# Conformer convolution end and final norm rebuilt in a four-layer hybrid trunk kernel

**Trace summary.** One profiled execution on the slowest core, in us unless ns is written; L12 is line 12 of the kernel. 1 busy time (PEld: TensorE's weight loads), 2 busy tenths in 40 slices (PEclk: granted clock), 3 DMA queues, 4 the chain that ended last, 5 costly groups with the idle time before them and its releaser, 6 DMA issues.

```text
span 1587.5 us, 32514 instructions
## 1 busy us (share of the span) xinstructions
PE 1532.7 (97%) x10364; PEld 1487.7 (94%) x10364; DVE 804.0 (51%) x1782; ACT 732.1 (46%) x1397; POOL 1081.6 (68%) x1037
## 2 busy tenths in 40 slices
PE   5999999999999999998999999999899999999997
PEld 5999999998999999886999999999788888999997
DVE  3365555106545413996555521576667776555412
ACT  5555444345444435555544433557534424444332
POOL 4557888774777678973777777666645655777674
PEclk9999999999999999999999999999999999999999
DMA  5434445443444655311556545544411224444453
GB/s 194 132 112 148 145 158 163 137 142 105 153 152 148 166 147 165 98 63 58 163 157 155 153 128 150 182 140 133 134 49 72 61 89 168 160 145 145 126 153 104
DMA packets 87679, 212.49 MB, mean 134 GB/s; under 512 B 25425, under 2 KB 33137, under 8 KB 87473
## 3 DMA queue, kind: packets, MB, share of 16 engines
q1 hardware_dynamic: 87600, 211.49, 43.5%
HBM read 201.80 MB, written 9.66 MB: 133 GB/s over the span
## 4 chain that ended last, share of the span: by engine, by line
PE 90%; DVE 5%; ACT 2%; issue 1%; DMA 1%; POOL 0%; DVEq 0%; SPq 0%; ACTq 0%; POOLq 0%
PE bank L854 26%; PE bank L855 25%; PE bank L856 25%; PE bank L1209 2%; PE bank L1077 2%; PE bank L1231 1%; PE bank L1220 1%; DVE ssq L1843 1%; DVE bank L2092 1%; PE bank L1269 1%; PE bank L1123 1%; ACT Gh L1388 0%; DMA fst<-in_d_st 0%; PE bank L1299 0%; DMA raw<-in_a_in 0%
## 5 line engine op out<-in xcount | busy, mean ns | idle before, releaser
L589 POOL TENSOR_TENSOR wlo<-raw,whi 128x512 fp32r<-128x512 f32 (+3 forms) x400 | 461.8, 1155 | 400.4 <-ACT whi L1353 368.1
L854 PE MATMUL bank<-Gh,whi 128*128 128x320 f32 x1928 | 604.5, 314 | 20.8 <-DVE Gl L1833 17.6
L856 PE MATMUL bank<-Gh,wlo 128*128 128x320 f32 x1928 | 596.8, 310 | 0.0
L855 PE MATMUL bank<-Gl,whi 128*128 128x320 f32 x1928 | 596.5, 309 | 0.0
L591 POOL TENSOR_TENSOR wlo<-raw,whi 128x512 fp32r<-128x512 f32 (+2 forms) x400 | 480.2, 1200 | 0.0
L1353 ACT ACTIVATE whi<-raw 128x1024 fp32r<-128x1024 f32 (+3 forms) x400 | 374.7, 954 | 50.7 <-PE bank L856 40.1
L854 PEld LDWEIGHTS bank<-Gh,whi 128*128 128x128 f32 x1928 | 362.8, 188 | 25.5 <-issue 16.3
L855 PEld LDWEIGHTS bank<-Gl,whi 128*128 128x128 f32 x1928 | 363.0, 188 | 1.5
L856 PEld LDWEIGHTS bank<-Gh,wlo 128*128 128x128 f32 x1928 | 362.8, 188 | 0.0
L854 PE MATMUL bank<-Hh,whi 128*128 128x320 f32 x912 | 285.7, 313 | 6.8 <-DVE Hl L2033 2.4
L855 PE MATMUL bank<-Hl,whi 128*128 128x320 f32 x912 | 282.9, 310 | 0.0
(11 more groups left out here) (349 smaller groups left out, 1813.8 us busy)
## 6 DMA issues: line engine op xcount, KB each, us to landing
raw<-in_f_up SPq DMA_DIRECT2D x176, 512.0 KB, 3.4
raw<-in_f_down SPq DMA_DIRECT2D x64, 384.0 KB, 3.2
raw<-in_f_down SPq DMA_DIRECT2D x64, 320.0 KB, 3.2
raw<-in_c_pw SPq DMA_DIRECT2D x24, 512.0 KB, 3.7
raw<-in_a_in SPq DMA_DIRECT2D x16, 512.0 KB, 3.6
raw<-in_d_qk SPq DMA_DIRECT2D x16, 512.0 KB, 3.8
raw<-in_d_vg SPq DMA_DIRECT2D x16, 512.0 KB, 3.6
raw<-in_a_out SPq DMA_DIRECT2D x8, 512.0 KB, 3.5
```

Of the source, the lines that this page charges most:

```text
L589: pool.tensor_tensor(wlo[k][:, 0:half], raw[k][:, 0:half], whi[k][:, 0:half].bitcast(F32), ALU.subtract).then_inc(half_ready, 1)
L854: nc.tensor.matmul(dst, wh, h, start=start and n == 0, stop=False)
L855: nc.tensor.matmul(dst, wh, lo, start=False, stop=False)
L856: ins = nc.tensor.matmul(dst, wl, h, start=False, stop=stop and end and n == len(tiles) - 1)
```

**Old kernel.**

| what | us |
|---|---|
| median time | 1587.34 |
| profiled execution, time / span | 1589.2 / 1587.5 |
| busy: PE / POOL / DVE / ACT | 1532.7 / 1081.6 / 804.0 / 732.1 |
| last unit of `c_pw1` done | 706.1 |
| last tile's convolution complete on DVE (L2105 ends) | 721.38 |
| last sum of squares on PE ends; root on ACT starts | 729.02; 729.48 |
| reciprocal of the layer norm, DVE L1848 | 730.04 to 732.20 |
| last product of the kernel ends on PE | 1576.00 |

**Task.**

```python
def conformer_conv(h, buf, w_pw1, b_pw1, w_dw, b_dw, ln_g, ln_b, w_pw2, b_pw2):
    a, gt = jnp.split(h @ w_pw1 + b_pw1, 2, axis=-1)
    z = a * jax.nn.sigmoid(gt)
    z, new_buf = causal_dwconv(z, buf, w_dw)            # width 31, per channel
    z = jax.nn.silu(layernorm(z + b_dw, ln_g, ln_b))    # over 1024 channels
    return z @ w_pw2 + b_pw2, new_buf
...
    x = rmsnorm(x, p['norm_final_g'])                   # x * rsqrt(mean(x*x) + EPS) * g
```

**Modification.** The taps of the last two tiles are shared out anew: tile 6 gets 9 on TensorE and 17 on VectorE (before 7 and 19), tile 7 gets 10 on TensorE, 8 on ScalarE with GpSimd, and 13 on VectorE (before 14, 0 and 17). VectorE takes in GpSimd's sum for tile 7 with one more add. The squares of the layer norm have four buffers instead of two. The root's function table is called for ahead of the squares, and the high part of the third unit of `c_pw2` is made there too. The first three output tiles of `c_pw2` are made together, channel tile by channel tile, in three banks. GpSimd makes the low parts of the first units of `c_pw2` after the convolution has been read. The final norm sums the squares into one column per 128 tokens, takes root and reciprocal of 128x3, and spreads the result over 128 partitions by three matmuls with the identity. Its table is called for one output tile ahead.

```diff
--- before.py
+++ after.py
@@ -37,8 +37,8 @@
 SLOTS = 4
 ARENA = 10976
 CONVW = 31
-PETAPS = (7, 7, 7, 7, 7, 7, 7, 14)
-ACTTAPS = (5, 5, 5, 5, 5, 5, 5, 0)
+PETAPS = (7, 7, 7, 7, 7, 7, 9, 10)
+ACTTAPS = (5, 5, 5, 5, 5, 5, 5, 8)
 DVETAPS = tuple(CONVW - p - a for p, a in zip(PETAPS, ACTTAPS))
 POOLW = (2, 4, 8, 16)
 CHUNK = 64
@@ -242,6 +242,7 @@
         vx_ready, sdec_ready, sx_done, ss_ready = sem("vx_ready"), sem("sdec_ready"), sem("sx_done"), sem("ss_ready")
         vn_ready, ws_done, su_done, s_ready = sem("vn_ready"), sem("ws_done"), sem("su_done"), sem("s_ready")
         o_done, osq_ready, osum_done, osd_ready = sem("o_done"), sem("osq_ready"), sem("osum_done"), sem("osd_ready")
+        end_std, end_inverse, end_spread = sem("end_std"), sem("end_inverse"), sem("end_spread")
         y_ready, y_stored, fout, stored = sem("y_ready"), sem("y_stored"), sem("fout"), sem("stored")
 
         def col(name, i=0):
@@ -266,6 +267,10 @@
 
         def blocks(ap):
             return ap.rearrange("p (b t) -> p b t", t=DEC)
+
+        def product_slots(m):
+
+            return [prod[m % 2][j] for j in ((0, 1, 2, 3, 4) if m < KT - 1 else (0, 1, 2, 3, 4, 6, 7, 8))]
 
         def overlapped(z):
 
@@ -310,8 +315,9 @@
         zpad = M[:, KT * NT:KT * NT + KT * CW]
         diag = [M[:, 7296 + i * 14 * P:7296 + (i + 1) * 14 * P] for i in range(2)]
         taken = [stat, mixb[2]]
+        csq = [sq[0], sq[1], tmb[0], tmb[1]]
         zrep = [Hh_spare[:, 0:40 * 38], Hl_spare[:, 0:40 * 38]]
-        prod = [[a[:, 40 * 38 + NT * j:40 * 38 + NT * (j + 1)] for j in range(6)] for a in (Hh_spare, Hl_spare)]
+        prod = [[a[:, 40 * 38 + NT * j:40 * 38 + NT * (j + 1)] for j in range(9)] for a in (Hh_spare, Hl_spare)]
 
 
         room = [[M, 0, ARENA], [Hh_spare, 0, spare], [Hl_spare, 0, spare]]
@@ -608,8 +614,8 @@
 
             def product_pairs(m):
 
-                p = prod[m % 2]
-                for j in (0, 2):
+                p = product_slots(m)
+                for j in range(0, ACTTAPS[m] - 1, 2):
                     pool.wait_ge(prod_ready, 5 * m + j + 2)
                     pool.tensor_tensor(p[j], p[j], p[j + 1], ALU.add).then_inc(prod_sums, 1)
 
@@ -623,6 +629,14 @@
                     pool.wait_ge(prod_added, m - 1)
                 pool.wait_ge(prod_sums, 4 * m + 3)
                 pool.tensor_tensor(p[5], p[4], p[2], ALU.add).then_inc(prod_sums, 1)
+
+            def last_product_sum():
+
+                p, m = product_slots(KT - 1), KT - 1
+                for n, (o, a, b) in enumerate(((0, 0, 2), (4, 4, 6), (1, 0, 4))):
+                    pool.wait_ge(prod_sums, 4 * m + (2, 4, 6)[n])
+                    pool.tensor_tensor(p[o], p[a], p[b], ALU.add).then_inc(prod_sums, 1)
+                pool.wait_ge(conv_read, KT)
 
             def add_products(m):
 
@@ -789,8 +803,11 @@
                             conv_units(m + 2)
                         if m + 1 < KT:
                             product_sum(m)
+                        if m == KT - 1:
+                            product_pairs(m)
                         if m >= 1:
                             add_products(m - 1)
+                    last_product_sum()
                     continue
                 if name == "f_up" and l == 0:
                     for b in range(n // 4):
@@ -1080,7 +1097,7 @@
 
                 def conv_mean(m):
 
-                    if ACTTAPS[m]:
+                    if m < KT - 1:
                         pe.wait_ge(prod_added, m + 1)
                     else:
                         pe.wait_ge(conv_read, m + 1)
@@ -1099,11 +1116,18 @@
                     conv_mean(m)
                 for m in range(KT):
                     pe.wait_ge(csq_ready, m + 1)
-                    ins = nc.tensor.matmul(acc[3][:, 0:NT], ones[:, :], sq[m % 2][:, 0:NT], start=m == 0, stop=m == KT - 1)
+                    ins = nc.tensor.matmul(acc[3][:, 0:NT], ones[:, :], csq[m % 4][:, 0:NT], start=m == 0, stop=m == KT - 1)
                     ins.then_inc(csq_read, 1)
                 pe.wait_ge(z_ready, KT)
                 fill(32)
-                out_phase("c_pw2", 2, lambda m: range(KT))
+                u0, h0 = START["c_pw2", 2], htile(2, False)
+                for kt in range(KT):
+                    for m in range(3):
+                        unit(u0 + m, m, Hh, Hl, acc[m][:, 0:NT], (kt,), start=kt == 0, ready=(h_ready, h0),
+                             end=kt == KT - 1, skip=kt)
+                for m in range(3, KT):
+                    pe.wait_ge(evac, u0 + m - 2)
+                    unit(u0 + m, m % 4, Hh, Hl, acc[m % 4][:, 0:NT], range(KT))
                 ffn(2)
 
             if layers > 3:
@@ -1337,9 +1361,18 @@
                     unit(u0 + m, m % 4, Hh, Hl, d_out_banks[m][:, 0:NT], range(KT))
                 ffn(3)
             pe.wait_ge(ssq_ready, KT * NORMS + KT - 1)
-            nc.tensor.matmul(stat[:, 0:NT], ones[:, :], ssq[:, :], start=True, stop=False)
+            firsts = (0, P, NT - P)
+            for i, a in enumerate(firsts):
+                nc.tensor.matmul(stat[:, i:i + 1], ssq[:, a:a + P], ones[:, 0:1], start=i == 0, stop=False)
             pe.wait_ge(sq_ready, KT * (NORMS + 1))
-            nc.tensor.matmul(stat[:, 0:NT], ones[:, :], sq[1][:, 0:NT], start=False, stop=True).then_inc(stat_done, 1)
+            for i, a in enumerate(firsts):
+                ins = nc.tensor.matmul(stat[:, i:i + 1], sq[1][:, a:a + P], ones[:, 0:1], start=False, stop=i == 2)
+            ins.then_inc(stat_done, 1)
+            pe.wait_ge(end_inverse, 1)
+            for i, (a, z) in enumerate(((0, P), (P, 2 * P), (2 * P, NT))):
+                ins = nc.tensor.matmul(mixb[0][:, a:z], R[:, i:i + 1].to_broadcast([P, P]), ident[:, a - firsts[i]:z - firsts[i]],
+                                       start=True, stop=True)
+            ins.then_inc(end_spread, 1)
 
 
 
@@ -1426,12 +1459,14 @@
                     if not last:
                         history(j + 2, i)
 
-            def down_body(l, b):
+            def down_body(l, b, last=False):
                 u0 = START["f_down", l]
                 for i in range(2):
                     for q in range(4):
                         ahead(u0, b, 4 * i + q, 0, 8)
                     residual(2 * l + 2, b * 2 + i, i, evac, b * 8 + (u0 + 4 * i + 4))
+                    if last and i == 0:
+                        nc.scalar.activation(spare1[:, 0:1], eps[:, 0:1], ACT.Sqrt)
                     if l == 0 and 2 * b + i >= 2:
                         if 2 * b + i == KT - 2:
                             act.wait_ge(p_turned, 1)
@@ -1463,7 +1498,7 @@
                     return
                 with act.Fori(1, 3) as b:
                     down_body(l, b)
-                down_body(l, 3)
+                down_body(l, 3, l == layers - 1)
 
             def out_phase(name, l, more=2):
 
@@ -1593,13 +1628,15 @@
                         act.wait_ge(prod_sums, 4 * (m - 1))
                     for j in range(ACTTAPS[m]):
                         k = DVETAPS[m] + j
-                        nc.scalar.activation(blocks(prod[m % 2][j]), windows(m % 2, k), ACT.Copy,
+                        nc.scalar.activation(blocks(product_slots(m)[j]), windows(m % 2, k), ACT.Copy,
                                              scale=col("c_dw", m * CONVW + k)).then_inc(prod_ready, 1)
+                split_hi(START["c_pw2", 2] + 2, 16 * (START["c_pw2", 2] // 4 + 1), 2, UNIT)
+                nc.scalar.activation(spare1[:, 0:1], eps[:, 0:1], ACT.Sqrt)
                 for m in range(KT):
                     act.wait_ge(centred, m + 1)
-                    if m >= 2:
-                        act.wait_ge(csq_read, m - 1)
-                    nc.scalar.activation(sq[m % 2][:, 0:NT], tile_of(Z3, m), ACT.Square).then_inc(csq_ready, 1)
+                    if m >= 4:
+                        act.wait_ge(csq_read, m - 3)
+                    nc.scalar.activation(csq[m % 4][:, 0:NT], tile_of(Z3, m), ACT.Square).then_inc(csq_ready, 1)
                 act.wait_ge(csq_read, KT)
                 nc.scalar.activation(sd[:, :], acc[3][:, 0:NT], ACT.Sqrt, scale=1.0 / D, bias=eps[:, 0:1]).then_inc(ln_std, 1)
                 nc.scalar.activation(sq[0][:, 0:1], eps[:, 0:1], ACT.Silu)
@@ -1610,7 +1647,7 @@
                     nc.scalar.activation(hbuf[m % 2][:, :], tmp[m % 2][:, :], ACT.Silu,
                                          scale=col("c_lg", m), bias=col("c_lb", m)).then_inc(h_mid, 1)
                     hidden_hi(h0 + m, m, m % 2)
-                out_phase("c_pw2", 2)
+                out_phase("c_pw2", 2, 3)
                 ffn(2)
 
             if layers > 3:
@@ -1811,7 +1848,8 @@
                 out_phase("d_out", 3, 4)
                 act.wait_ge(stored, 16 * GDN_STORED)
                 ffn(3)
-            std(stat_done, NORMS + 1, std_ready)
+            act.wait_ge(stat_done, NORMS + 1)
```

(18 more changed lines are left out.)

**Outcome.** The kernel needs nearly the same time, 0.32% less.

The kernel after takes 1584.38 us (median of 18 runs, 1581.18 to 1588.04) against 1590.07 us before (median of 18, 1585.64 to 1592.64). The ratio is 0.9968, with a 95% interval of 0.9962 to 0.9975: faster by 5.7 us, where 12 us had been forecast. The profiled span went from 1587.5 to 1582.9 us.

What follows compares the result with a forecast made beforehand. TensorE bounds the kernel, but at the two changed places a chain over VectorE, ScalarE and TensorE decides. 1587.3 - 9.8 (convolution layer) - 2.0 (final norm) = 1575.5 us, range 1572.5 to 1579.5.

Steps and rivals of the forecast that it cites:

- The convolution's taps: Convolution's end: six fewer VectorE taps on tiles 6 and 7 give 2.8 us, one more add takes 0.5; 2.2 counted.
- Squares and root: Before `c_pw2`: four buffers cut the sum of squares from 5.62 to about 4.5 us, gaining 1.1; early root table 0.4.
- Three tiles together: `c_pw2`: TensorE runs through eight tiles in 28.2 us, in place of 34.3 to the last output tile; 6.1 gained.
- One reading: `c_pw2` before the change: TensorE waited for each pair `Hh`, `Hl`, its clock then granted at 0.53 for 7 us.
- The final norm: Kernel's end, square to first multiplication: small matmul rounds, root and reciprocal take about 2.1 us, not 4.1; 2.0 gained.
- The slower side: Clock falls to 0.53 throughout `c_pw2`: 28.2 us become 51, time about 1598 us; chance of slower 0.02.

**Why the forecast had the direction right and the size twice too large.**

**The main cause.** The forecast was 1575.5 us (1572.5 to 1579.5), 12 us less than 1587.3; measured were 5.7 us less, ratio 0.9968 (0.9962 to 0.9975). The largest part of what was missing is 3.4 us behind the output of the convolution layer, the second pointwise product. Three output tiles that end together hand VectorE a backlog. GpSimd's operations on the next weights then fall on VectorE's two steps with both operands in SBUF (the low part `Gl` of the next layer's input, and the running sum of squares) and stretch them to as much as 1.6 or 1.7 us in place of 0.5. A tile of the residual took up to 4.27 us and 3.13 on average, where it takes 2.05 undisturbed and TensorE makes one in 3.52, so the backlog was still there at the eighth tile. The next layer's first unit waited 1.9 us for VectorE. With GpSimd's operations cut to 8 columns there (the rest of those low weights left out), all else alike, the reciprocal behind the layer came 3.39 us earlier and the ratio was 0.9948 (0.9934 to 0.9961). With GpSimd as it was and only VectorE's sum cut to 8 columns in seven of the eight tiles (the rest of that sum left out) it came 2.45 us earlier, and the ratio was 0.9941 (0.9927 to 0.9955).

By these runs a VectorE step with both operands in SBUF waits for GpSimd's operation: a sum of only 8 columns took 1.27 us beside GpSimd and 0.16 us without it, and the add with a PSUM operand stayed at 0.54. The Trainium skill, page SBUF — State Buffer, section "SBUF: two separate sides", says that a VectorE operation with two SBUF inputs and a GpSimd operation that reads SBUF take one shared port pair as an exclusive lock: whichever starts first has it for the whole instruction, and the other is blocked. By that rule the trace agrees.

Of the rest of the 6.3 us that were missing, the clock's fall in the sum of squares took 1.7 in the profiled execution, and the final norm 0.8. With the 3.4 that is 5.9 us. The profiled execution also has 0.9 us behind the last multiplication that the forecast did not have, and a long untouched stretch that is 0.85 us longer.

**The convolution's taps: right.** Six taps fewer for VectorE less one more add were forecast at 2.2 us. Measured 2.23: from the last unit's eviction to the end of the convolution 13.05 us in place of 15.28.

**Squares and root: the size was missed, by the clock.** It was said that four buffers let the sum of squares run through in 4.5 us, 1.1 gained, and that the early table gives 0.4 more. In the kernel after the sum took 6.3 us, as the granted clock was at 0.50, the 1.2 GHz level, from about 721 to 724.5 us, after TensorE had idled 0.5 and 1.1 us. That fall took both gains: the stretch from the convolution's end to the first product of the layer's output became 0.15 us longer (13.35 in place of 13.20). In two other traces with the same instructions up to there the clock stayed at 1.00, the sum took 4.6 us and the stretch 11.7, so the mechanism gives the 1.5 us of the forecast, and the fall takes 1.7. What decides whether it comes stays open: in the kernel before TensorE idled 1.6 and 1.2 us there, longer than after, and the clock was 1.00. The Trainium skill, page TensorE: Matmul & The Clock Gate, section "Part 1: The HAM clock gate (the "warmup" mystery)", puts a lightly used TensorE at 1.2 GHz and a busy one at 2.4; the two levels are those of the trace.

**Three tiles together: right for TensorE, wrong for the layer.** The forecast had TensorE make the eight output tiles without a gap in 28.2 us; measured were 28.26, with the clock at 1.00. The step that failed is the next one, the 6.1 us taken as gain of the whole layer. It priced the stretch by TensorE alone and left out that each tile needs VectorE, ScalarE and VectorE again before the next layer can read it. Made one after the other again, the tiles needed 39.37 us from the first product to the reciprocal behind the layer, together with a free VectorE 33.11, so 6.3 us are to be had. The kernel needed 36.50 and so got 2.9 of them. About half of the 6.3 is the clock: one after the other it was granted at 0.57 on average over 8 us, an estimated loss of 3.4 us. One reading was off without changing the sum: before the change TensorE waited for five of the eight channel tiles of its input, 2.3 us in all, and not for each.

**The final norm: mis-sized.** The forecast put 2.1 us in place of 4.1 between the last square and the first multiplication; it is 2.9, so 1.2 gained and not 2.0. Spreading the three columns took 1.46 us on a TensorE that was below its full clock (0.60 between 1574 and 1576 us). In the run with spare matmuls ahead of the squares, where the clock stood at 0.92 during the spreading, it took 0.90. With the old norm alone put back the kernel took 1585.07 us, ratio 0.9975 (0.9964 to 0.9987), and the first multiplication came 5.2 us behind the last product, as before, against 4.0 with the columns.

**The slower side: it did not come.** It would have needed half the clock through all of the layer's output; the clock there was 1.00. Its sum also had a slip: at the 0.53 that it names, 28.2 us become 53.2 and not 51, and the time about 1600 us.

**Left open.** Behind the last multiplication the span went on for 3.2 to 3.5 us in the traces of all variants with the new convolution end, in the one of the kernel before for 2.5. Putting the old norm back did not change it. Its cause wasn't found. Open too is what the low clock behind the two waits for `Gl` costs the whole kernel. In the trace of the old norm the same waits met the full clock, and TensorE's first ten products behind the last wait started within 2.0 us in place of 3.5.

**What to carry to other kernels.**

When a reordering makes one engine finish several tiles at once, price the chain that consumes a tile on the other engines too, and compare it with the producer's time per tile; a consumer that kept pace with room to spare has to work off the backlog. Look in that chain for VectorE operations with two SBUF operands, and for what GpSimd runs at that moment: each may wait for nearly all of GpSimd's operation. Where TensorE works in short bursts between waits, read its clock from more than one trace before a gain or a loss there is explained.

**What the runs showed of the hardware.**

- A VectorE add of 128x8 took 1.27 us while GpSimd's 128x512 operation ran, and 0.16 us without it; GpSimd's own operation went from 1.29 to 1.54 us when VectorE came first.
- The same instructions met a clock of 0.50 in three executions and of 1.00 in two, at the sum of squares; the difference was 1.7 us. A kernel whose TensorE idled longer there met 1.00.
- Twelve small TensorE matmul records at the end of the kernel took more than the 0.46 us of the root and the reciprocal of 128x3 between them: six of 128x1 took 0.84 us, and six of 128x128 or 128x64 took 1.46 us.
